# PEER routing with 80 candidate pairs per head, expert numbers picked per half of the heads, and eight modulation chunks among the query products

### What does this kernel compute?

```python
def _peer(x, w_q, sub_keys, u_tab, v_tab):
    q = (xt @ w_q).astype(jnp.float32).reshape(T, PEER_HEADS, 2, PEER_DK // 2)   # 256 x 8 x 2 x 128
    s = jnp.einsum('thpd,hpkd->thpk', q, sub_keys.astype(jnp.float32))           # 128 keys each
    s1, i1 = lax.top_k(s[:, :, 0], PEER_TOPK)                                    # 16 of 128, sorted
    s2, i2 = lax.top_k(s[:, :, 1], PEER_TOPK)
    n_cand = PEER_TOPK * PEER_TOPK                                               # 256
    cand_s = (s1[..., :, None] + s2[..., None, :]).reshape(T, PEER_HEADS, n_cand)
    cand_i = (i1[..., :, None] * PEER_NKEYS + i2[..., None, :]).reshape(T, PEER_HEADS, n_cand)
    top_s, pos = lax.top_k(cand_s, PEER_TOPK)
    idx = jnp.take_along_axis(cand_i, pos, axis=-1)
    gate = jax.nn.softmax(top_s, axis=-1)
    ...
```

### What was edited?

Three things are changed in the routing stage. The 256 sums become 80, in four blocks of ranks (0 to 1 with 16, 2 to 3 with 8, 4 to 7 with 4, 8 to 15 with 2), and the ranks are worked out from a position in this list. Ranks and expert numbers are made for each half of the heads right behind its selection. Modulation chunks 0 to 7 stand behind query products 8 to 15 on TensorE in place of behind all scores; as they use PSUM bank 3, the query products go through three banks in place of four.

```diff
--- before.py
+++ after.py
@@ -1610,7 +1610,9 @@
         V1 = arena(10240, NT, NPH, TOPK)
         U1 = arena(10752, NT, NPH, TOPK)
         U1f = arena(11264, NT, NPH, TOPK)
-        cand = arena(11776, PH, TOPK, TOPK)
+        NCAND = 5 * TOPK
+        cand = arena(11776, PH, NCAND)
+        digit = arena(11776 + PH * NCAND, 4, NT, PH // 2, TOPK)
         eqs = arena(13824, PH, TOPK, TOPK)
         TS = arena(15872, NT, PH, TOPK)
         pos = arena(16128, NT, PH, TOPK)
@@ -1627,8 +1629,8 @@
 
         def after_q(n):
             return [x for x in ss_names if BATCH[x[1]][1] == n] if n < NPH else []
-        pq_pe = steps("pe", [x for n in range(NPH) for x in [("q", n)] + after_q(n)] + ss_names[-NT:] +
-                      [("l", m) for m in range(NG0 * KC)] + tr_names)
+        pq_pe = steps("pe", [x for n in range(NPH) for x in [("q", n)] + after_q(n) + ([("l", n - KC)] if n >= KC else [])] +
+                      ss_names[-NT:] + [("l", m) for m in range(KC, NG0 * KC)] + tr_names)
         pq_ac = steps("act", ["gt"] + [x for n in range(NPH) for x in [("q", n)] + after_q(n)] + ss_names[-NT:] +
                       [("row", g) for g in range(NG0)] + ["exp"])
         pq_dv = steps("dve", ["max", "sel"] + tr_names)
@@ -1675,19 +1677,8 @@
                                                    start=True, stop=True)
                             at += NK
                     pq_pe.mark(ins, x)
-            for n in range(NPH):
-                ring_wait(e, first_q + n // 4)
-                if n >= 4:
-                    pq_ac.wait(e, ("q", n - 4))
-                for k in range(KC):
-                    ins = nc.tensor.matmul(PS[:, n % 4, 0:T], slot(first_q + n // 4)[:, k, (n % 4) * P:(n % 4 + 1) * P],
-                                           hT[:, k, :], start=(k == 0), stop=(k == KC - 1))
-                pq_pe.mark(ins, ("q", n))
-                if after_q(n):
-                    scores(after_q(n))
-            scores(ss_names[-NT:])
-            pq_ac.wait(e, ss_names[-1])
-            for m in range(NG0 * KC):
+
+            def vectors(m):
                 g, k = m // KC, m % KC
                 e.wait_ge(s_lw[m % LBUF], 16 * (m // LBUF + 1))
                 ins = mod_chunk(l_bank[g], l_buf[m % LBUF], k, silu_c[:, 2, k:k + 1].broadcast_to([P, 32]))
@@ -1695,6 +1686,22 @@
                     e.wait_ge(s_lb[g % 2], 16 * (g // 2 + 1))
                     ins = mod_bias(l_bank[g], l_bias[g % 2])
                 pq_pe.mark(ins, ("l", m))
+            for n in range(NPH):
+                ring_wait(e, first_q + n // 4)
+                if n >= 3:
+                    pq_ac.wait(e, ("q", n - 3))
+                for k in range(KC):
+                    ins = nc.tensor.matmul(PS[:, n % 3, 0:T], slot(first_q + n // 4)[:, k, (n % 4) * P:(n % 4 + 1) * P],
+                                           hT[:, k, :], start=(k == 0), stop=(k == KC - 1))
+                pq_pe.mark(ins, ("q", n))
+                if after_q(n):
+                    scores(after_q(n))
+                if n >= KC:
+                    vectors(n - KC)
+            scores(ss_names[-NT:])
+            pq_ac.wait(e, ss_names[-1])
+            for m in range(KC, NG0 * KC):
+                vectors(m)
             pq_dv.wait(e, "sel")
             for a in range(3):
                 for t in range(NT):
@@ -1710,7 +1717,7 @@
             pq_ac.mark(nc.scalar.copy(GT, MOD[:, 5, :]), "gt")
             for n in range(NPH):
                 pq_pe.wait(e, ("q", n))
-                pq_ac.mark(nc.scalar.copy(QT[:, n, :], PS[:, n % 4, 0:T]), ("q", n))
+                pq_ac.mark(nc.scalar.copy(QT[:, n, :], PS[:, n % 3, 0:T]), ("q", n))
                 scores(after_q(n))
             scores(ss_names[-NT:])
             for g in range(NG0):
@@ -1741,38 +1748,58 @@
             V1h = V1.rearrange("p t (h a) k -> p t h a k", a=2)
             U1h = U1f.rearrange("p t (h a) k -> p t h a k", a=2)
             HH = PH // 2
+
+            def candidates(h0):
+                hs = slice(h0, h0 + HH)
+                for t in range(NT):
+                    for at, i0, i1, w in ((0, 0, 2, 16), (32, 2, 4, 8), (48, 4, 8, 4), (64, 8, 16, 2)):
+                        out = cand[:, HH * t:HH * t + HH, at:at + (i1 - i0) * w].rearrange("p h (i j) -> p h i j", j=w)
+                        ins = V.tensor_tensor(out, bc(V1h[:, t, hs, 0, i0:i1], 3, w), bc(V1h[:, t, hs, 1, 0:w], 2, i1 - i0), ALU.add)
+                c(ins)
+                th = [(t, h) for t in range(NT) for h in range(HH)]
+                top16([cand[:, HH * t + h, :] for t, h in th], [TS[:, t, h0 + h, :] for t, h in th],
+                      [posu[:, t, h0 + h, :] for t, h in th])
+
+            def ranks(h0):
+                hs = slice(h0, h0 + HH)
+                p, (low, sh, wide, rest) = posu[:, :, hs, :], [digit[:, j].bitcast(U32) for j in range(4)]
+                V.tensor_copy(U1f[:, :, 2 * h0:2 * h0 + PH, :], Uu[:, :, 2 * h0:2 * h0 + PH, :])
+                V.tensor_scalar(low, p, TOPK - 1, None, ALU.bitwise_and)
+                c(V.tensor_scalar(sh, p, 4, None, ALU.logical_shift_right))
+                V.tensor_tensor(wide, p, low, ALU.subtract)
+                c(V.tensor_scalar(sh, sh, 1.0, 0.0, ALU.subtract, ALU.max))
+                c(V.scalar_tensor_tensor(wide, wide, float(TOPK), low, ALU.min, ALU.add))
+                c(V.tensor_tensor(wide, wide, sh, ALU.logical_shift_left))
+                V.tensor_scalar(partu[:, 0, :, hs, :], wide, 4, None, ALU.logical_shift_right)
+                c(V.tensor_scalar(rest, wide, TOPK - 1, None, ALU.bitwise_and))
+                c(V.tensor_tensor(partu[:, 1, :, hs, :], rest, sh, ALU.logical_shift_right))
+                for a in range(2):
+                    ins = V.tensor_copy(partf[:, a, :, hs, :], partu[:, a, :, hs, :])
+                c(ins)
+
+            def pick(h0):
+                hs = slice(h0, h0 + HH)
+                for t in range(NT):
+                    for a in range(2):
+                        hit = eqs[:, 0:HH]
+                        c(V.tensor_tensor(hit, bc(partf[:, a, t, hs], 3, TOPK),
+                                          iota[:, 0:TOPK].unsqueeze(1).unsqueeze(1).broadcast_to([P, HH, TOPK, TOPK]),
+                                          ALU.is_equal))
+                        c(V.tensor_tensor(hit, hit, bc(U1h[:, t, hs, a, :], 2, TOPK), ALU.mult))
+                        c(V.tensor_reduce(sel[:, a, t, h0 * TOPK:(h0 + HH) * TOPK].rearrange("p (h k) -> p h k", h=HH), hit, AX, ALU.add))
             for i, (lo, hi) in enumerate(BATCH):
                 pq_ac.wait(e, [x for x in ss_names if x[1] == i][-1])
                 tn = [(t, n) for t in range(NT) for n in range(lo, hi)]
                 top16([S[:, t, n, :] for t, n in tn], [V1[:, t, n, :] for t, n in tn], [Uu[:, t, n, :] for t, n in tn])
                 if hi % PH:
                     continue
-                h0 = (hi - PH) // 2
-                hs = slice(h0, h0 + HH)
-                for t in range(NT):
-                    ins = V.tensor_tensor(cand[:, HH * t:HH * t + HH], bc(V1h[:, t, hs, 0, :], 3, TOPK),
-                                          bc(V1h[:, t, hs, 1, :], 2, TOPK), ALU.add)
-                c(ins)
-                flat = cand.rearrange("p h a b -> p h (a b)")
-                th = [(t, h) for t in range(NT) for h in range(HH)]
-                top16([flat[:, HH * t + h, :] for t, h in th], [TS[:, t, h0 + h, :] for t, h in th],
-                      [posu[:, t, h0 + h, :] for t, h in th])
-            c(V.tensor_copy(U1f, Uu))
-            c(V.tensor_scalar(partu[:, 0], posu, 4, None, ALU.logical_shift_right))
-            c(V.tensor_scalar(partu[:, 1], posu, TOPK - 1, None, ALU.bitwise_and))
-            c(V.tensor_copy(partf, partu))
-
+                candidates((hi - PH) // 2)
+                ranks((hi - PH) // 2)
+                pick((hi - PH) // 2)
             g = sel[:, 2].rearrange("p t (h k) -> p t h k", h=PH)
             for t in range(NT):
                 ins = V.tensor_tensor(g[:, t], TS[:, t], TS[:, t, :, 0:1].broadcast_to([P, PH, TOPK]), ALU.subtract)
             pq_dv.mark(ins, "max")
-            for t in range(NT):
-                for a in range(2):
-                    c(V.tensor_tensor(eqs, bc(partf[:, a, t], 3, TOPK),
-                                      iota[:, 0:TOPK].unsqueeze(1).unsqueeze(1).broadcast_to([P, PH, TOPK, TOPK]),
-                                      ALU.is_equal))
-                    c(V.tensor_tensor(eqs, eqs, bc(U1h[:, t, :, a, :], 2, TOPK), ALU.mult))
-                    c(V.tensor_reduce(sel[:, a, t, :].rearrange("p (h k) -> p h k", h=PH), eqs, AX, ALU.add))
             pq_ac.wait(e, "exp")
             g16v = sel[:, 2].rearrange("p t (h k) -> p (t h) k", h=PH)
             c(V.tensor_reduce(sm[:, 144:160], g16v, AX, ALU.add))
```

### What did one profiled run look like?

How to read it: one execution, slowest core, us unless ns; L and a number is a source line. 1 busy time by engine, 2 the same in 40 slices (tenths; PEclk the granted TensorE clock), 3 DMA queues, 4 the chain that set the end, 5 groups by cost and what they waited for, 6 DMA issues and landing times. The chain is left out here.

```text
span 2774.0 us, 46896 instructions
## 1 busy us (share of the span) xinstructions
PE 2526.9 (91%) x18674; PEld 2107.5 (76%) x18674; DVE 1903.3 (69%) x2868; ACT 1330.5 (48%) x1740; POOL 39.1 (1%) x74
## 2 busy tenths in 40 slices
PE   6999999797788999999999597899999697899996
PEld 3875999673458999999999496588888684788885
DVE  3775666549986666666666565478888664688885
ACT  3553343210454444444444344367776352577774
POOL 1000000000000000000000000000000100000000
PEclk8999999997899999999999798899999798899998
DMA  7244000247675555555655550379998530599993
GB/s 283 91 149 157 3 3 2 100 167 256 208 246 179 188 187 184 188 187 184 189 188 183 222 184 22 132 290 365 366 362 314 229 122 34 214 365 364 366 364 146
DMA packets 132035, 553.72 MB, mean 200 GB/s; under 512 B 11079, under 2 KB 13303, under 8 KB 106535
## 3 DMA queue, kind: packets, MB, share of 16 engines
q1 hardware_dynamic: 126814, 532.79, 52.7%
q0 software_dynamic: 5072, 18.77, 2.0%
HBM read 549.36 MB, written 2.16 MB: 199 GB/s over the span
## 5 line engine op out<-in xcount | busy, mean ns | idle before, releaser
L254 PE MATMUL PS<-over,over 128*128 128x512 f32 (+1 forms) x3040 | 1063.3, 350 | 40.2 <-DVE over L1975 11.2
L255 PE MATMUL PS<-over,over 128*128 128x512 f32 (+1 forms) x3040 | 1054.6, 347 | 0.0
L256 PE MATMUL PS<-over,over 128*128 128x512 f32 (+1 forms) x3040 | 1053.3, 346 | 0.0
L254 PEld LDWEIGHTS PS<-over,over 128*128 128x128 f32 x3040 | 583.6, 192 | 111.0 <-issue 28.6
L256 PEld LDWEIGHTS PS<-over,over 128*128 128x128 f32 x3040 | 582.7, 192 | 70.0
L255 PEld LDWEIGHTS PS<-over,over 128*128 128x128 f32 x3040 | 583.7, 192 | 66.6 <-issue 0.5
L2916 DVE TENSOR_TENSOR over<-ring,over 128x2048 fp32r<-128x2048 f32 x240 | 548.8, 2291 | 77.6 <-ACT over L2857 76.5
L2857 ACT CAST over<-ring 128x2048 fp32r<-128x2048 f32 x240 | 457.9, 1914 | 37.5 <-PE PS L256 37.5
L1975 DVE TENSOR_TENSOR over<-ring,over 128x1024 fp32r<-128x1024 f32 x256 | 312.7, 1222 | 105.8 <-ACT over L1948 105.8
L1948 ACT CAST over<-ring 128x1024 fp32r<-128x1024 f32 x256 | 267.6, 1046 | 177.3 <-PE PS L256 173.9
L1955 ACT ACTIVATE ring<-PS 128x256 f32<-128x256 f32 x128 | 49.2, 384 | 234.6 <-PE PS L256 234.6
(11 more groups left out here) (459 smaller groups left out, 2468.5 us busy)
## 6 DMA issues: line engine op xcount, KB each, us to landing
ring<-in_w_gate SPq DMA_DIRECT2D x80, 1024.0 KB, 5.0
ring<-in_w_up SPq DMA_DIRECT2D x80, 1024.0 KB, 7.3
ring<-in_w_down SPq DMA_DIRECT2D x80, 1024.0 KB, 7.7
ring<-in_mod_w SPq DMA_DIRECT2D x64, 1024.0 KB, 7.1
ring<-in_peer_u SPq DMA_DIRECT2D x128, 512.0 KB, 3.5
ring<-in_peer_v SPq DMA_DIRECT2D x128, 512.0 KB, 4.1
ring<-in_w_in SPq DMA_DIRECT2D x12, 2048.0 KB, 11.0
ring<-in_dn_w SPq DMA_DIRECT2D x8, 2048.0 KB, 8.2
```

Of the source, the lines that this page charges most:

```text
L254: nc.tensor.matmul(out, lhs[0], rhs[0], start=start, stop=False)
L255: nc.tensor.matmul(out, lhs[0], rhs[1], start=False, stop=False)
L256: return nc.tensor.matmul(out, lhs[1], rhs[0], start=False, stop=stop)
```

### How fast was the old version?

| quantity | value |
|---|---|
| median of 3 executions | 2781.94 us (2778.98 to 2785.12) |
| the profiled execution: time, span | 2775.88 us, 2774.0 us |
| busy over the span: PE, DVE, ACT | 2526.9 us (91%), 1903.3 us (69%), 1330.5 us (48%) |
| routing stage, first query product on PE | 577.78 us |
| routing stage, last scores copied out by ACT | 644.75 us |
| routing stage, last modulation chunk with its bias ends on PE | 707.86 us |
| routing stage, transposes start on PE | 713.01 us |
| one modulation chunk on PE, from one to the next where it waits for its transfer | 2.71 us |

### Faster or slower?

The edit hardly moved the run time (-0.36%).

| kernel | median | ratio to the kernel before, 95% interval |
|---|---|---|
| before | 2781.19 us (8 executions) | 1 |
| changed | 2772.43 us (8 executions) | 0.9964 [0.9954, 0.9974] |

The changed kernel is faster: 0.36% of 2781.19 us is 10.0 us, with an interval of 7.2 to 12.8 us; the two medians differ by 8.8 us, which lies in it. The profiled execution of the changed kernel took 2770.1 us of span. The first lines of its page, the busy time and number of instructions of each engine, hardly differ from before; VectorE is busy 11.2 us less.

What follows compares the result with a forecast made beforehand. VectorE was taken to bound the routing stage, TensorE's chunks nearly as long. Savings of 14.7 and 2.0 us, less 4.4 and 2.4, gave 9.9 us; 2.0 us back left 7.9, so 2774.0 us, range 2768.5 to 2779.5 us.

Steps and rivals of the forecast that it cites:

- VectorE bounds the stretch: Routing stage: VectorE works without a gap from 616.36 us until the weights are ready for the first transposes at 713.01 us.
- TensorE's modulation chunks close behind: TensorE, routing stage: the modulation chunks, ending at 707.86 us before the change, are nearly as long a path as VectorE's.
- TensorE's chunks were forecast to end near 695 us: TensorE, end of the routing stage: with eight chunks gone from the tail, they end near 695 us and set nothing.
- The selection of the best 16 over eight lists of 80: VectorE: a straight line in width gives about 8.0 us at 80 wide, so two selections save 14.7 us.
- The short sums: VectorE: eight short additions cost about 1.4 us where two wide ones took 2.40, saving 2.0 us in both halves.
- The two sets of ranks: VectorE: two sets of a dozen chained operations cost 6.0 us in place of about 1.6, adding 4.4 us.
- The strongest way to slower: VectorE: integer operations at 0.43 us each and half the short lists' saving add some 6 us: 2788 us; slower had chance 0.06.
- The picks of half the heads: VectorE: 24 operations near 1.26 us in place of 12 near 2.32, adding 2.4 us.
- the exponential's exposed time: Behind all picks: table load and exponential, about 1.7 us, and a handoff are no longer hidden, costing 2.0 us.
- the forecast gain of 7.9 us: Routing stage: 9.9 us less on VectorE, with 2.0 us given back for table load, exponential and handoff.
- the last scores come later and yet before VectorE asks: Routing stage: with the chunks moved, the last scores come some 8 us later, still before VectorE asks for them.

### Why was the prediction right, and where it missed?

The main cause of the measured outcome: with 80 candidates in place of 256, VectorE, which sets the end of the routing stage, has 14.4 us less to do, and the two other parts of the change keep that from turning into waits. From the end of VectorE's wait for the scores of queries 4 to 7 to the start of the transposes on TensorE, a part called the stretch here, the stage took 96.65 us before and 86.80 us after, 9.85 us less; the measured ratio of 0.9964 [0.9954, 0.9974] is 10.0 us. Of the 14.4 us the ranks and picks in two halves take 4.1 us back, and 0.48 us are a wait for the exponential of the softmax. The kernels with parts of the change show how the parts need each other (all but the first have the three PSUM banks; early picks alone were not measured):

| change made | stretch, us | VectorE's waits in it, us | ratio, 95% interval |
|---|---|---|---|
| none | 96.65 | 0 | 1 |
| short lists alone | 95.10 | 12.87 for the exponential | 0.9991 [0.9982, 1.0001] |
| moved chunks alone | 97.14 | 0.52 for scores | 1.0004 [0.9994, 1.0013] |
| short lists, early picks | 95.47 | 9.11 for the exponential | 0.9992 [0.9982, 1.0002] |
| early picks, moved chunks | 99.94 | 0.48 for the exponential | 1.0017 [1.0007, 1.0026] |
| short lists, moved chunks | 91.13 | 8.94 for scores | 0.9973 [0.9962, 0.9983] |
| all three | 86.80 | 0.48 for the exponential | 0.9964 [0.9954, 0.9974] |

Point by point:

- That VectorE bounds the stretch, with TensorE's modulation chunks close behind, was right. Moving the chunks alone left the stretch at 97.14 us with TensorE waiting 17.54 us for VectorE. Shortening the lists alone made VectorE wait 12.87 us for the exponential, which ScalarE makes only behind its copy of the last modulation row. TensorE's chunks were forecast to end near 695 us; they ended at 699.37 us in an execution that was 2.99 us late when the stretch began, and set nothing.
- The selection of the best 16 over eight lists of 80, drawn as a straight line from 10.01 us at 128 wide and 15.35 us at 256, was forecast at 8.0 us and took 8.01 us. The short sums were forecast at 1.4 us and took 1.34. Together these two terms save 16.8 us, as forecast (16.7).
- The two sets of ranks were forecast at 6.0 us and took 5.67 us, in place of 1.6: 4.1 us more, for a forecast of 4.4. The strongest way to slower that was named, chained integer operations of 0.43 us each and a selection that saves only half, did not come: they took 0.22 to 0.29 us, and a selection fell from 15.35 to 8.01 us.
- The picks of half the heads (expert numbers, found by comparing, multiplying and summing) were forecast at 1.26 us for each of 24 operations; the two sets take 30.18 us in place of 27.88, 2.3 us more for a forecast of 2.4. One operation takes 1.22 to 1.23 us, and 1.26 us pass from one start to the next. The Trainium skill, page "VectorE: DVE Perf Modes", section "The TRN2 errata — SBUF-src ops pay a fixed extra latency per instruction", gives an fp32 add of N elements as (N + 151) / 0.96 ns, from which 1224 ns is an estimate for 1024 elements. The comparisons and multiplications of this trace agree with it.
- The step that failed is the exponential's exposed time, taken as 2.0 us for table load, exponential and handoff. VectorE waited 0.48 us for it. The table load (1.28 us) ran at 700.04 us, right behind ScalarE's copy of the last modulation row, 4.4 us ahead of the exponential: it does not wait for the subtraction that the exponential waits for. With 256 candidates it ran 18 us ahead (697.02 and 714.99 us). Only the exponential itself was left, 0.42 us, with 0.06 us of handoff. That is the larger part of the difference between the forecast gain of 7.9 us and the stretch's 9.85 us; the ranks give 0.3 us of it.
- On the table load the Trainium skill, page "ScalarE: Activation LUTs", section "What ACT_TABLE_LOAD costs", has some 1283 ns for the load and some 1380 ns for a drain at every switch to a different set. The load agrees with the trace, where it took 1.28 us. A drain of that length is not in the rows: with the lists short, the picks early and the chunks back at the tail, the load begins 0.01 us behind a copy that ends at 714.80 us, and the exponential 0.02 us behind the load.
- That the last scores come later and yet before VectorE asks was right for the changed kernel: they are in SBUF at 657.51 us, and VectorE asks at 666.66 us. The delay was undersized: counted from the start of the stretch they come after 38.16 us in place of 28.39, so 9.8 us later and not some 8. And the prediction booked the early picks only as a cost, though they are what gives this room, so that this step held was in part luck. With the ranks and picks of all heads at the end VectorE's own work is 4.1 us shorter (82.19 against 86.32 us), and it waits 8.94 us for scores, so the stretch is 91.13 us.

The forecast of 2774.0 us stood against 2772.43 us measured. It started from 2781.94 us, the median of three executions, where eight give 2781.19 us. The terms of the selections, sums, ranks and picks came out within 0.3 us each; the table load did not, the delay of the last scores was too small, and the part of the early picks was not seen.

### What carries over to other kernels?

Where two engines end a stage nearly together, price a cut of the longer chain by the second chain: here 14.4 us less work on VectorE gave 1.55 us alone, 5.5 us once TensorE's chain was cut as well, and 9.85 us with the early picks. Work moved into the slack of one engine makes that engine's other products later, so the engine that waits for them needs something to do meanwhile: ranks and picks that cost 4.1 us more as two halves saved 8.94 us of waiting for scores. Before a table load is added to a chain, look whether ScalarE is idle ahead of the function that needs it: here the load ran in that idle time, 4.4 us ahead, and only the function counted.

### What did the hardware show?

Max, index and replace operations on short lists follow a straight line in the width down to 80 elements: 8.01, 10.02 and 15.35 us for a selection over eight lists of 80, 128 and 256, so by this line, as an estimate, each selection still has some 4.7 us that do not depend on the width (10.02 us less the 5.33 us that the next 128 elements add). Integer shifts, masks and subtractions on 128 elements took 0.22 us with one tensor and 0.29 us with two; the fp32 subtraction of 128 elements took 0.29 us as well.
